# Adding the gating bias on VectorE instead of TensorE in a hybrid decoder layer

### What does this kernel compute?

```python
def _sgu_prompt(u, gv, w_s, b_s):
    n, s, _ = u.shape
    nc = s // CHUNK                                   # CHUNK = 128
    vc = gv.reshape(n, nc, CHUNK, GM_HEADS, HEAD_DIM) # 8 heads of 64
    sv = jnp.einsum('hts,bnshd->bnthd', jnp.tril(w_s), vc) + b_s.T[:, :, None]
    return u * sv.reshape(n, s, GM_WIDTH)
...
mix = jnp.concatenate([_attn_prompt(q, k, v, attn_sinks[l]),
                       _sgu_prompt(u, gv, w_s[l], b_s[l])], axis=-1) @ w_o[l]
```

### What does the change do?

The product of 64 rows that put the bias into PSUM is gone, with its two inputs, their loads, their semaphores and the two VectorE operations that split the bias. The bias now comes as 16 more columns of the packed constants `cpk`, copied once into a tile of 128 x 2 x 8. The one multiply of 512 columns in `attended` becomes eight operations of 64 columns, each (bank 4 + scalar per row) times u.

```diff
-CPK_C, ..., CPK_SINK, CPK = 0, 136, 184, 202, 210, 218, 226
+CPK_C, ..., CPK_SINK, CPK_BS, CPK = 0, 136, 184, 202, 210, 218, 226, 242
...
-        bsx = sb("bsx", [64, 2, 128], BF16)
+        bsv = sb("bsv", [128, 2, 8], F32)
...
-        ind = RR.take(512, BF16)[0:64, :]
+        RR.take(512, BF16)
...
-            e.dma_start(out=bsf, in_=bsr.rearrange("r (g t) -> r g t", g=2)).then_inc(d_bsr, 16)
...
-            e.dma_start(out=ind, in_=hind).then_inc(d_ind, 16)
...
                 if p == 1:
                     e.wait_ge(s_ws, 1)
-                    e.wait_ge(d_ind, 16)
...
-                w, grp = (wsTs_sb, 1) if p == SMP else (wsT_sb, 0)
-                e.matmul(out=bank(4), lhsT=bsx[:, grp, :], rhs=ind, start=True, stop=False)
+                w = wsTs_sb if p == SMP else wsT_sb
                 for h in range(8):
                     ins = e.matmul(out=bank(4)[:, h * 64:(h + 1) * 64], lhsT=w[:, h, :], rhs=gvb[:, h * 64:(h + 1) * 64],
-                                   start=False, stop=(h == 7))
+                                   start=True, stop=True)
                 ins.then_inc(s_sg, 1)
...
                 e.wait_ge(s_sg, m)
                 e.wait_ge(s_gu, m)
-                e.tensor_tensor(out=mixcat[:, 512:1024], in0=bank(4), in1=u_sb, op=ALU.mult).then_inc(s_tsg, 1)
+                for h in range(8):
+                    c = slice(h * 64, (h + 1) * 64)
+                    ins = e.scalar_tensor_tensor(out=mixcat[:, 512 + h * 64:576 + h * 64], in0=bank(4)[:, c],
+                                                 scalar=bsv[:, 1 if p == SMP else 0, h:h + 1], in1=u_sb[:, c],
+                                                 op0=ALU.add, op1=ALU.mult)
+                ins.then_inc(s_tsg, 1)
...
             e.memset(cvb, 1.0).then_inc(s_cm, 1)
+            own.done(e.tensor_copy(out=bsv[:].rearrange("p g h -> p (g h)"), in_=cpk_sb[:, CPK_BS:CPK_BS + 16]))
+            own.settle()
             ada(0)
 
-            e.wait_ge(d_bsr, 16)
-            own.done(e.tensor_copy(out=bsx[:], in_=bsf))
-            own.settle()
-            e.tensor_tensor(out=bsx[32:64, :, :], in0=bsf[32:64, :, :], in1=bsx[32:64, :, :], op=ALU.subtract)
             ada(1)
...
+    bs2 = np.concatenate([b_s0.T, np.tile(b_s0[:, :8].T, (16, 1))], 1)
```

More of the change, by code:

```diff
@@ L49 @@
 NXB = 4
-CPK_C, CPK_BADA, CPK_POS, CPK_INV, CPK_M01, CPK_SINK, CPK = 0, 136, 184, 202, 210, 218, 226
+CPK_C, CPK_BADA, CPK_POS, CPK_INV, CPK_M01, CPK_SINK, CPK_BS, CPK = 0, 136, 184, 202, 210, 218, 226, 242
 class Own:
@@ L140, in build_nc @@
     trilT = din("trilT", [2, 128, 128])
-    bsr = din("bsr", [64, 256])
-    hind = din("hind", [64, 512])
     masks = din("masks", [128, 4, 2, 128])
@@ L311, in build_nc @@
         kin = x1s[0][:, 768:912].bitcast(I32).rearrange("p (a b) -> p a b", b=8)
-        bsf = x1s[1][0:64, 0:256].rearrange("p (g t) -> p g t", g=2)
         def ada_buf(c):
@@ L329, in build_nc @@
         d_id, d_cpk, d_bg2, d_ada3 = sem("d_id"), sem("d_cpk"), sem("d_bg2"), sem("d_ada3")
-        d_bsr, d_ind, d_row = sem("d_bsr"), sem("d_ind"), sem("d_row")
+        d_row = sem("d_row")
         d_ln, d_mask, d_wsT, d_wsTs, d_trl = sem("d_ln"), sem("d_mask"), sem("d_wsT"), sem("d_wsTs"), sem("d_trl")
@@ L1765, in _prep @@
         "vecs": vecs, "wsT": np.ascontiguousarray(wsT), "trilT": np.ascontiguousarray(trilT),
-        "bsr": bsr, "hind": hind,
         "identin": np.eye(128, dtype=f32),
@@ L1789, in _prep @@
         m["cpk"] = np.ascontiguousarray(np.concatenate(
-            [cT, b_adaT, pos, np.tile(invf[None, :], (128, 1)), m01c, np.tile(A(attn_sinks)[0:1], (128, 1))], 1).astype(f32))
+            [cT, b_adaT, pos, np.tile(invf[None, :], (128, 1)), m01c, np.tile(A(attn_sinks)[0:1], (128, 1)), bs2], 1).astype(f32))
         in_maps.append(m)
```

### Where does the old version spend its time?

How to read it: one execution, slowest core, us unless ns; L and a number is a source line. 1 busy time by engine, 2 the same in 40 slices (tenths; PEclk the granted TensorE clock), 3 DMA queues, 4 the chain that set the end, 5 groups by cost and what they waited for, 6 DMA issues and landing times.

```text
span 856.5 us, 15491 instructions; the slowest of 8 cores (846.5 to 856.5 us)
## 1 busy us (share of the span) xinstructions
PE 779.3 (91%) x5219; PEld 437.6 (51%) x5219; DVE 429.0 (50%) x907; ACT 334.2 (39%) x582; POOL 259.1 (30%) x353
## 2 busy tenths in 40 slices
PE   2747789989999888989999999999999999999995
PEld 0323345554555454555556654665466546654872
DVE  5224277777667677524374426532753175316416
ACT  2236369898778878423103300340034103310210
POOL 5122168778676757530010001100100010001001
PEclk9999999999899899999999999999999999999998
DMA  9999969981349991899342003200230023001201
GB/s 147 163 172 187 152 105 184 194 177 56 113 105 190 198 187 69 166 221 189 66 147 75 1 1 128 95 2 1 102 121 2 1 80 117 1 1 74 75 2 49
DMA packets 49365, 88.03 MB, mean 103 GB/s; under 512 B 8804, under 2 KB 31460, under 8 KB 49256
## 3 DMA queue, kind: packets, MB, share of 16 engines
q0 software_dynamic: 34944, 37.62, 31.5%
q1 hardware_dynamic: 14344, 49.42, 17.4%
HBM read 106.30 MB, written 20.32 MB: 148 GB/s over the span
## 4 chain that ended last, share of the span: by engine, by line
PE 64%; DMA 8%; POOL 8%; issue 8%; DVE 6%; ACT 4%; another core or an unknown queue 1%; DVEq 0%; POOLq 0%; ACTq 0%; SPq 0%
PE ps L991 18%; PE ps L968 17%; PE ps L964 17%; DMA W<-w_in 5%; PE ps L762 4%; PE ps L929 2%; PE ps L732 2%; POOL RX L593 1%; DMA RX<-xs 1%; POOL rstd L555 1%; POOL RX L598 1%; DMA RX<-xp 1%; ACT RX L1235 1%; DMA x1d<-RX 1%
## 5 line engine op out<-in xcount | busy, mean ns | idle before, releaser
L1230 ACT ACTIVATE sg<-ps 128x384 f32<-128x384 f32 (+1 forms) x132 | 62.2, 472 | 328.9 <-PE ps L964 328.9
L1508 DVE TENSOR_TENSOR RH<-sg,ps 128x384 bf16<-128x384 f32 (+1 forms) x132 | 70.0, 531 | 173.7 <-PE ps L968 130.7
L991 PE MATMUL ps<-W,RH 128*128 128x512 bf16 x704 | 152.9, 379 | 0.0
L762 PE MATMUL ps<-W,RH 128*128 128x512 bf16 (+1 forms) x552 | 121.6, 372 | 13.5 <-DMA W<-w_in 9.1
L991 PEld LDWEIGHTS ps<-W,RH 128*128 128x128 bf16 x704 | 68.8, 98 | 82.4
L553 POOL TENSOR_SCALAR rsP<-mvP 128x1 f32<-128x1 f32 x17 | 14.7, 862 | 291.7 <-DVE mvP L1317 285.3
L968 PE MATMUL ps<-RH,RX 128*128 128x384 bf16 (+1 forms) x528 | 93.0, 320 | 0.0
L964 PE MATMUL ps<-RH,RX 128*128 128x384 bf16 (+1 forms) x528 | 92.5, 319 | 0.5 <-DVE RH L1508 0.5
L968 PE MATMUL ps<-RH,WA 128*128 128x384 bf16 (+1 forms) x528 | 91.9, 317 | 0.0
L964 PE MATMUL ps<-RH,WA 128*128 128x384 bf16 (+1 forms) x528 | 91.9, 317 | 0.0
L762 PEld LDWEIGHTS ps<-W,RH 128*128 128x128 bf16 x552 | 54.3, 102 | 66.9 <-issue 24.7
(11 more groups left out here) (173 smaller groups left out, 985.7 us busy)
## 6 DMA issues: line engine op xcount, KB each, us to landing
RR<-x1d SPq DMA_DIRECT2D x24, 512.0 KB, 3.3
RX<-w_ada POOLq DMA_DIRECT2D x11, 1024.0 KB, 24.7
x1d<-RX SPq DMA_DIRECT2D x17, 512.0 KB, 6.8
yp<-RR SPq DMA_DIRECT2D x15, 512.0 KB, 2.6
RX<-xp SPq DMA_DIRECT2D x12, 512.0 KB, 6.9
xa<-x1d SPq DMA_DIRECT2D x10, 512.0 KB, 5.1
W<-w_down POOLq DMA_DIRECT2D x2, 2048.0 KB, 28.0
WA<-w_gate POOLq DMA_DIRECT2D x1, 2816.0 KB, 28.2
```

Source lines behind the costliest of these rows:

```text
L762: ins = e.matmul(out=out[:, 0:w], lhsT=hT[:, k, :], rhs=w_in_sb[:, k, c0:c0 + w], start=(k == 0), stop=(k == 7))
L991: ins = e.matmul(out=bank(b + half), lhsT=hidT[:, f, t * 128:(t + 1) * 128], rhs=wd_sb[:, f, half * 512:(half + 1) * 512], start=(f == 0), ...
L1230: e.activation(out=sg[:, (f % 2) * 384:(f % 2) * 384 + N], in_=bank(2 * (f % 2))[:, 0:N], func=AF.Silu).then_inc(s_si, 1)
L1508: e.tensor_tensor(out=hidT[:, f, 0:N], in0=sg[:, (f % 2) * 384:(f % 2) * 384 + N], in1=bank(2 * (f % 2) + 1)[:, 0:N], op=ALU.mult).then_in ...
```

### What were the times without the change?

| | |
|---|---|
| median of 3 runs | 855.43 us (853.08 to 857.48) |
| the profiled execution | 858.05 us |
| its span, slowest core | 856.5 us |
| spans of the 8 cores | 846.5 to 856.5 us |
| mean granted TensorE clock of the cores | 0.978 to 0.991 |
| PE busy | 779.3 us (91%) |
| DVE busy | 429.0 us (50%) |
| ACT busy | 334.2 us (39%) |
| POOL busy | 259.1 us (30%) |
| chain that ended last | PE 64%, DMA 8%, POOL 8%, issue 8%, DVE 6%, ACT 4% |

### What was expected?

TensorE was taken to bound most mixer steps, with VectorE, GpSimd or a transfer ending some. The sum was 855.4 - 3.5 + 2.8 + 1.2 = about 856 us; predicted 856.0 us, 8 times in 10 between 850.5 and 862.0.

### Did it help?

Run time stayed within half a per cent, up by 0.33%.

| | before | after |
|---|---|---|
| median of 21 runs | 856.19 us | 858.88 us |
| ratio to before, 95% interval | | 1.0033 (1.0022 to 1.0044) |
| the profiled execution, its span | 858.05 us, 856.5 us | 857.98 us, 856.4 us |
| PE busy on the slowest core | 779.3 us | 768.3 us |
| DVE busy on the slowest core | 429.0 us | 441.6 us |

A forecast was written before the change was run, and what follows sets the result against it.

The forecast's parts named there:

- no change that counts: Whole kernel: time within 0.5% of before, at about 856 us; chance 0.62.
- The gain, 3.5 us: Mixer steps: bias product's 0.32 us of TensorE removed from the chain, gained in 11 of 17 steps, 3.5 us.
- The cost of an operation, 0.19 us at 64 columns: VectorE's gating: one operation starts 0.19 us after another; eight need about 1.6 us, 0.9 us more per tile.
- The slack of 0.4 us before the mix transposes: Steps without an adaLN product: 0.9 us more exceeds the slack, TensorE waits 0.5 us in five or six, 2.5 to 3 us.
- The end of the stage, 1 to 1.5 us: Last tile's multiply on the chain and one VectorE-bound step near 335 us: 1 to 1.5 us more.
- The cost terms: Mixer stage: 2.8 us for TensorE's waits in ordinary steps and 1.2 us for the last tile and a VectorE-bound step.
- The other side, 861 us: Steps chained through VectorE: 0.9 us carries over in ten of 17, costing 9 us against 3 gained; slower by over 0.5%: 0.26.
- The loads and the setup: Start of the kernel: removed setup work and two small loads lie under the large transfers and give nothing.

### Why the prediction's time held and its gain did not

The main cause of the measured 2.8 us: VectorE's eight operations need 0.94 us more per tile than the one multiply, TensorE waits for part of that, and nothing comes back for the product taken off TensorE. With the eight operations alone, product kept, the kernel was 1.0047 (1.0030 to 1.0064) times the time before; with the product alone taken away it was 1.0005 (0.9988 to 1.0022).

- **The time.** Forecast 856.0 us, 850.5 to 862.0, with "no change that counts" likeliest. Measured 858.88 beside 856.19, a ratio of 1.0033. The time lies in the range and the change within half a per cent, but the forecast difference was 0.6 us and the measured one 2.8. That it held is in part luck: the term that failed, 3.5 us, is only 0.4% of the time, and in the costs two misses of opposite sign nearly cancelled (below).
- **The gain, 3.5 us.** This is the step that failed. The prediction took the product's 0.32 us off the chain of waits, called TensorE the limit in 11 of 17 steps, a count for which it gave no row, and subtracted 3.5 us. Its removal gave nothing that could be measured (-1.0 to +1.9 us by the interval), and executing it twice cost nothing either (0.9995, 0.9976 to 1.0013). From the projection of q, k and v to the key transposes the time is set by ScalarE's copy and VectorE's rotation: in an ordinary step the rotation's last operation starts 5.20 us after the projection and the key transposes 5.7 to 5.8 us after it, with no product, one or two. The product was filler in that stretch; only in the last interval did it count, by some 0.2 us. Its room became a wait: at the key transposes 9.0 us a core before, 15.5 without the product. The sign was in the trace before: on one core 9 of the key transposes waited for the rotation already, 9.5 us in all, and in another step a gap of 0.15 us stood for 0.32 us of room. A chain of waits can run through such work on TensorE and so name work that could go without gain.
- **The cost of an operation, 0.19 us at 64 columns.** Estimated between two rows at 17 and 128 columns; measured 0.192. The eight take 1.62 us where 1.6 was forecast.
- **The slack of 0.4 us before the mix transposes.** The mechanism is right, its worth was put too high: 0.5 us was forecast as lost in each of "five or six" steps with no adaLN product. Two such steps, the eighth and the fourteenth, grew by 0.55 us between the key and the mix transposes, the first and the sixteenth by 0.37 and 0.34; a fifth differs too much from run to run. The steps with an adaLN product were thought free of it, and that was wrong: there TensorE waited up to 0.3 us for adaLN results that VectorE now evacuates behind the eight operations, and the third to fifth steps grew by 0.2 us and the tenth by 0.54 in the same stretch. Not all of this lengthens the stage: from the seventh step to the fourteenth the traces are 1.9 us longer, and over the other steps but the last no growth is seen.
- **The end of the stage, 1 to 1.5 us.** Too small: the last interval of mix transposes alone grew by 2.0 us. The larger part is a fall of TensorE's clock that the prediction hadn't: a wait for VectorE ahead of the scores went from 1.6 to 2.1 us, and behind it the granted clock fell to 0.50 (1.2 GHz) on 7 of 8 cores. On average over the cores the output product there took 4.43 us instead of 3.63. On the core whose clock stayed up the interval took 11.15 us, on the others 12.5 to 12.8, and 10.4 to 10.6 before.
- **The sum.** The cost terms together, 2.8 + 1.2 = 4.0 us, are what the eight operations alone cost (4.0, 2.6 to 5.5), though the ordinary steps cost less than their 2.8 (1.9 in the traces) and the end more than its 1.2 (2.0). The gain of 3.5 us that was set against them did not exist. That the full change measures lower (1.0033) than the eight operations alone (1.0047) is no proof of a small gain, since the intervals overlap and the traces give nearly the same length, 266.2 and 266.1 us.
- **The other side, 861 us.** It supposed that the 0.9 us would carry over in ten steps. It doesn't: VectorE's pauses behind the gating operation take most of it up. On core 3, in the mixer stage, its wait for ScalarE's gating values went from 8.3 us (11 times) to 2.1 (3 times), and that for the next tile's transposes from 15.0 to 10.5.
- **The loads and the setup.** Rightly left out: the first mix transposes start at 81.4 us before and 81.1 after, as means over the cores, and at 81.5 to 82.2 in the traces of the other kernels.

What stays open: how exactly the cost divides between the last two tiles and the rest. With only these two treated as before (product on TensorE, one multiply) the traces give back 1.5 of 2.9 us: the last interval is as before, 10.39 us, and the growth from the seventh to the fourteenth step stays. But they are one execution each, and the time (1.0025, 1.0008 to 1.0041) doesn't separate this from an even spread.

### What carries over to other kernels?

Before work is taken off the busiest engine, find the next point where that engine meets a result of another, and ask which of the two arrives later. Where it waits there already, the work in front is filler, however busy the engine and whatever the chain of waits names; here TensorE was 91% busy, and even a gap of 0.15 us was such a sign. Splitting one wide operation into eight narrow ones has a price that two rows of other widths give well (0.19 us each here), but that price has to be set against the slack at each consumer, including the operations queued behind. The last tile of a stage can pay more than an ordinary one: here 2.0 us in the last interval against 0.2 to 0.55 in the ordinary steps that paid.

### What did the runs show of the hardware that was not expected?

Windows of the timeline of core 3, after the change (us, then busy time and instructions of PE, PEld, DVE, ACT, POOL, then the granted TensorE clock, DMA share, GB/s):

```profile
334.00:336.00 2.00, 0.62 (x9) 0.46 (x8) 1.90 (x7) 1.58 (x2) 1.32 (x3) 1.00 0.00 0
336.00:338.00 2.00, 1.02 (x10) 0.76 (x12) 0.84 (x4) 1.51 (x3) 1.86 (x2) 0.84 0.00 0
338.00:340.00 2.00, 2.00 (x10) 0.64 (x7) 0.00 (x0) 1.99 (x5) 1.94 (x2) 0.50 0.22 90
340.00:342.00 2.00, 2.00 (x9) 0.81 (x8) 0.40 (x1) 1.98 (x3) 1.86 (x2) 0.80 0.42 172
342.00:344.00 2.00, 2.00 (x32) 1.34 (x31) 1.65 (x4) 0.28 (x2) 0.34 (x1) 1.00 0.78 223
```

Before the change the same stretch ran at 1.00 throughout. A delay on VectorE thus made TensorE's wait 2.1 us where it had been 1.6, and that was followed by half speed, which on this core cost 1.6 us more than the half microsecond of waiting. The fall isn't certain: the output product there took over 4 us in 7 of 8 cores after the change, in 2 of 8 with the eight operations and the product kept, although the wait was 2.1 to 2.2 us on every core of both, and in none before or with only the last two tiles treated as before, where the wait was 1.6. Within the kernel with the product kept, the last interval took 12.9 and 13.1 us on the two cores whose clock fell and 11.4 to 11.5 on the six others. Why it falls on one core and not on another is not shown. By the rule that TensorE's default is the throttled clock and activity releases it (the Trainium skill, "TensorE: Matmul & The Clock Gate", section "What's actually happening"), the trace agrees: the granted clock fell behind an idle stretch, not under load.

A second identical product right behind the first took 0.22 us from start to start, where the single one is followed by other work after 0.32 us (243.19 to 243.51).
